# Small inputs at the head of ScalarE's queue, x and the first slab alone on the sync queue, bias rows copied after the first group

## What was changed

`norm_col` and `w_dt` are loaded first on ScalarE's queue, then the two inputs of the bias rows, `ident`, and six further small inputs. The sync queue has group 0 of x, the first slab, and groups 1 to 5. The one semaphore becomes four. ScalarE splits `w_dt` and prepares group 0 before it copies the bias rows, and it stores these itself. VectorE scales `qk_col` after group 1.

```diff
@@ sync
             load_x(0)
-            sp.dma_start(w_dt[:, :, :], io["w_dt"]).then_inc(consts_in, 16)
             load_w(1)
-            for name, out in (("norm_col", norm_col[:, :]), ("qk_col", qk_col[:, :]), ("conv_wT", cw[:, :, :]), ("conv_bT", cb[:, :]),
-                              ("head_ones", head_ones[:, :]), ("windowT", window[:, :, :]), ("ident", ident[:, :]), ("skip_col", skip[:, :])):
-                sp.dma_start(out, io[name]).then_inc(consts_in, 16)
-            load_x(2)
-            load_x(4)
-            sp.wait_ge(tab_copied, ROW_PARTS)
-            sp.dma_start(scr["rows"], rows).then_inc(tab_stored, 16)
+            for L in range(1, NL):
+                load_x(L)
@@ scalar
-            act.dma_start(relb[:, :], io["rel_bias1"]).then_inc(table_in, 16)
-            act.dma_start(onehot, io["onehot"]).then_inc(table_in, 16)
-            for L in (1, 3, 5):
-                region, at, n = LOADS[L]
-                src = at + (KV if region == "F" else 0)
-                act.dma_start(raw_of(region)[:, :, at:at + n], io["xT"][:, :, src:src + n]).then_inc(x_in[L], 16)
+            act.dma_start(norm_col[:, :], io["norm_col"]).then_inc(first_in, 16)
+            act.dma_start(w_dt[:, :, :], io["w_dt"]).then_inc(first_in, 16)
+            act.dma_start(relb[:, :], io["rel_bias1"]).then_inc(onehot_in, 16)
+            act.dma_start(onehot, io["onehot"]).then_inc(onehot_in, 16)
+            act.dma_start(ident[:, :], io["ident"]).then_inc(ident_in, 16)
+            for name, out in (("qk_col", qk_col[:, :]), ("conv_wT", cw[:, :, :]), ("conv_bT", cb[:, :]),
+                              ("head_ones", head_ones[:, :]), ("windowT", window[:, :, :]), ("skip_col", skip[:, :])):
+                act.dma_start(out, io[name]).then_inc(consts_in, 16)
...
+            act.wait_ge(first_in, 32)
+            high_w(0)
+            prepare(0)
             for i in range(ROW_PARTS):
                 act.wait_ge(tab_made, i + 1)
                 act.copy(rows[:, i * ROW_W:(i + 1) * ROW_W], (banks + [y_bank])[i][0:H, 0:ROW_W]).then_inc(tab_copied, 1)
-            act.wait_ge(consts_in, 16 * 9)
-            high_w(0)
-            prepare(0)
+            act.wait_ge(tab_copied, ROW_PARTS)
+            act.dma_start(scr["rows"], rows).then_inc(tab_stored, 16)
+            act.wait_ge(consts_in, 16 * 6)
             high_w(1)
@@ tensor
-            pe.wait_ge(table_in, 32)
+            pe.wait_ge(onehot_in, 32)
...
-            pe.wait_ge(consts_in, 16 * 9)
+            pe.wait_ge(ident_in, 16)
@@ vector
-            dve.wait_ge(consts_in, 16 * 9)
-
-            dve.tensor_scalar(qk_col[:, 0:1], qk_col[:, 0:1], HD ** -0.5, None, ALU.mult).then_inc(cleared, 1)
+            dve.wait_ge(first_in, 32)
@@ vector, after group 1
                 if L == 1:
+                    dve.wait_ge(consts_in, 16 * 6)
+                    dve.tensor_scalar(qk_col[:, 0:1], qk_col[:, 0:1], HD ** -0.5, None, ALU.mult).then_inc(cleared, 1)
                     dve.wait_ge(tab_made, ROW_PARTS)
```

More of the change, by code:

```diff
@@ L304, in project @@
         XT, NEW = (sums, k_turn), tiny
-        consts_in, table_in, ones_set, cleared = sem("consts_in"), sem("table_in"), sem("ones_set"), sem("cleared")
+        first_in, ident_in, consts_in, onehot_in, ones_set, cleared = sem("first_in"), sem("ident_in"), sem("consts_in"), sem("onehot_in"), sem("ones_set"), sem("cleared")
         tab_made, tab_copied, tab_stored, tab_spread = (sem(f"tab_{n}") for n in ("made", "copied", "stored", "spread"))
```

## The program it belongs to

```python
h = _rmsnorm(x, norm_w)
proj = h @ w_in                       # q | k | v | g | z | xBC | dt
q = _rmsnorm(q, q_norm_w); k = _rmsnorm(k, k_norm_w)
bias = rel_bias[_t5_bucket(...)]      # spread over queries and keys
...
a = o_attn * silu(g)
s = _rmsnorm(y_ssd * silu(z), ssd_norm_w)
return x + concat([a, s]) @ w_out
```

## Baseline

| | |
|---|---|
| time, median of 3 runs | 1154.1 us (1150.01 to 1157.19) |
| profiled execution | 1155.15 us, span 1153.3 us |
| spans of the 8 cores | 1125.1 to 1153.3 us |
| busy share TensorE / VectorE / ScalarE | 84% / 47% / 31% |
| busy TensorE, VectorE, ScalarE from 20 to 30 us | 0 / 0 / 2.59 us |
| data moved in the first 40 us | 173, 305, 286 and 223 GB/s in each 10 us |

### One profiled run, no edit

The page is one execution under the profiler, slowest core; times in us unless marked ns, Lnnn a source line. Parts: engine busy times, 40 slices in busy tenths (PEclk is TensorE's granted clock), DMA queues, the critical chain, the costliest instruction groups (busy, mean ns, idle before and its releaser), DMA issues. The chain is left out here.

```text
span 1153.3 us, 17740 instructions; the slowest of 8 cores (1125.1 to 1153.3 us)
## 1 busy us (share of the span) xinstructions
PE 968.8 (84%) x6971; PEld 925.1 (80%) x6971; DVE 542.3 (47%) x1169; ACT 360.7 (31%) x613; POOL 142.9 (12%) x210
## 2 busy tenths in 40 slices
PE   2578589899999999899999999999063999986497
PEld 0357589799999999799999999999063998974497
DVE  0886545656454654633333333332241565636543
ACT  1653512413232223323333333332120343421231
POOL 0111000000000000033333333332200000000100
PEclk9988799998888888889999999999565898975589
DMA  9300141310331020324355355231498698922034
GB/s 255 129 1 1 52 110 29 95 50 3 76 94 42 6 74 19 106 87 114 116 157 149 97 151 163 80 113 55 118 243 242 154 220 223 294 58 74 19 131 126
DMA packets 75715, 124.72 MB, mean 108 GB/s; under 512 B 13040, under 2 KB 61984, under 8 KB 72290
## 3 DMA queue, kind: packets, MB, share of 16 engines
q1 hardware_dynamic: 72426, 119.67, 37.1%
q10 hardware_dynamic: 3208, 3.93, 1.2%
HBM read 98.23 MB, written 34.29 MB: 115 GB/s over the span
## 5 line engine op out<-in xcount | busy, mean ns | idle before, releaser
L869 PE MATMUL bank<-p_K_hi,p_w_hi 128*128 128x258 f32 (+5 forms) x592 | 195.2, 330 | 25.0 <-issue 10.8
L869 PE MATMUL bank<-p_w_hi,p_K_hi 128*128 128x256 f32 (+1 forms) x704 | 203.5, 289 | 0.0
L869 PE MATMUL bank<-p_w_hi,p_K_lo 128*128 128x256 f32 (+1 forms) x704 | 199.4, 283 | 0.0
L869 PE MATMUL bank<-p_w_lo,p_K_hi 128*128 128x256 f32 (+1 forms) x704 | 199.4, 283 | 0.0
L869 PE MATMUL bank<-p_K_lo,p_w_hi 128*128 128x258 f32 (+5 forms) x592 | 190.9, 323 | 0.0
L869 PE MATMUL bank<-p_K_hi,p_w_lo 128*128 128x258 f32 (+5 forms) x592 | 190.7, 322 | 0.0
L869 PEld LDWEIGHTS bank<-p_K_hi,p_w_hi 128*128 128x128 f32 (+1 forms) x592 | 120.2, 203 | 29.8 <-issue 18.6
L869 PEld LDWEIGHTS bank<-p_w_lo,p_K_hi 128*128 128x128 f32 (+1 forms) x704 | 131.5, 187 | 0.0
L869 PEld LDWEIGHTS bank<-p_w_hi,p_K_lo 128*128 128x128 f32 (+1 forms) x704 | 131.4, 187 | 0.0
L869 PEld LDWEIGHTS bank<-p_w_hi,p_K_hi 128*128 128x128 f32 (+1 forms) x704 | 131.4, 187 | 0.1
L869 PEld LDWEIGHTS bank<-p_K_hi,p_w_lo 128*128 128x128 f32 (+1 forms) x592 | 120.2, 203 | 3.5 <-issue 1.9
(11 more groups left out here) (269 smaller groups left out, 1739.4 us busy)
## 6 DMA issues: line engine op xcount, KB each, us to landing
p_w_raw<-w_slabs SPq DMA_DIRECT2D x26, 1024.0 KB, 6.2
a_k_high<-kT SPq DMA_DIRECT2D x32, 336.0 KB, 6.9
a_table<-bias SPq DMA_DIRECT2D x16, 545.5 KB, 9.9
ahead_w_lo_raw<-w_outT SPq DMA_DIRECT2D x16, 512.0 KB, 4.5
kT<-p_k_hi SPq DMA_DIRECT2D x8, 673.0 KB, 10.0
kT<-p_k_lo SPq DMA_DIRECT2D x8, 673.0 KB, 10.7
a_k_low<-kT SPq DMA_DIRECT2D x16, 336.0 KB, 8.6
v_all<-p_v_sb SPq DMA_DIRECT2D x8, 640.0 KB
```

The source lines that it names most:

```text
L869: last = pe.matmul(out, left, right, start=k == 0 and i == 0, stop=k == KT - 1 and i == 2)
```

## On the chip

Run time went down by 1.1%.

The kernel after takes 1143.0 us (median of 20 runs) against 1153.9 us for the kernel before (median of 20 runs): 10.9 us less. The ratio is 0.9892, with a 95% interval of 0.9872 to 0.9912, which is 10 to 15 us of 1154.

A forecast was written before the change was run, and what follows sets the result against it. The prediction took the start to be bound by the last of nine small loads, and later groups by VectorE and TensorE. Its sum was 1154.1 - 19.5 (earlier square) + 0.5 (bias copies) = 1135 us, range 1126 to 1145.

The forecast's parts named there:

- the two terms that set the start: Before the first square: group 0's landing and ScalarE's issuing of ten loads, each put at about 11 us.
- the wait for the last of nine small loads: At the start: VectorE idle to 30.5 us, ScalarE waiting 7.9 us; removing it moves the square to about 11, gaining 19.5 us.
- group 0 should land near 11 us: First load of x: with small loads about 1.95 MB, at 1.73 MB in 10 us, then 3.05 MB in ten.
- ScalarE's issuing was put at about 11 us: ScalarE's queue before its first wait: ten loads to issue, estimated to take about 11 us.
- the copies of the bias rows hide between group 0 and the slab: ScalarE's five copies before the first slab's split: 2 us, mostly hidden behind VectorE's work on group 0; 0.5 us charged.
- the shift carries to the end: After the start: each group is bound by VectorE and TensorE, so the 19.5 us gained should carry to the end.
- Group 1 arrived in time: Second group of x: needed near 26 us, 14.7 us after the square; 4.5 MB moved by about 19 us.
- The way to the other side: Later stages give 20 us back through clock or transfers; ScalarE's wait for six constants holds the slab, 3 us: 1157 us.

## Review

### Why the prediction was right in direction and range, and wrong in size

The forecast was 1135 us, from a gain of 19 us. The kernel took 1143.0 us beside 1153.9 us: a gain of 10.9 us, inside the range of 1126 to 1145 us but little over half of the forecast size. The range held by its width: neither of the two terms that set the start came near the 11 us given for it.

**The main cause is the earlier start of the work on group 0 of x, and it has two halves: the wait for the last of nine small loads is gone, and ScalarE comes to group 0 sooner.** The first square starts at 20.2 us instead of 30.8 (medians of the 8 cores), 10.6 us earlier, and the kernel gains 10.9 us. The first half is the one forecast. In the kernel before, VectorE and ScalarE waited for the last small load (skip_col) until 30.5 us on the slowest core, though group 0 had landed at 0.74 + 16.6 = 17.3 us. For ScalarE this wait was 4.6 to 7.9 us on the 8 cores, a median of 5.5 us. The prediction did not price the second half by itself: ScalarE had been issuing later groups of x until 21.4 us and then copied the bias rows until 24.6 us, where it now issues until 18.5 us and copies afterwards. Both halves are needed. With only the semaphore divided in the kernel before, the start was 25.3 us, since issuing and copies still took ScalarE until 25.2 us. With the new places and order but ScalarE waiting for all nine loads again, it was 26.6 us, since the last small load landed only then (28.0 us on the slowest core). The times of these two kernels (1148.1 us beside 1150.2, and ratio 0.9973 with an interval of 0.9928 to 1.0019) can't be told from no gain; the starts in the traces carry this point, the times don't contradict it. Of the three engines only VectorE began with the wait for the nine loads in the kernel before: TensorE made the bias products first and ScalarE copied them. And one of the nine, w_dt, was issued ahead of the first slab and not behind it.

**The step that failed: "group 0 should land near 11 us".** It landed at 19.4 us on the slowest core and at a median of 19.0 us over the 8 cores, where it had been 19.4 us before the change: the change did not bring it earlier. The sum had divided group 0 and the small loads, about 1.95 MB, by the rates of the kernel before, as if nothing queued behind group 0 took bytes from it, and as if these rates held in the new order.

- *Traffic behind it.* By 19.4 us the core had moved about 3.7 MB (123 GB/s for 10 us, 259 GB/s for 9.4 us), nearly twice what group 0 and the small loads are. The first slab is 1.05 MB, so bytes of it and of at least the next group went ahead of group 0's last ones. With the sync engine waiting until group 0 had landed before it issued anything else, the start moved from 20.2 to 14.3 us and the kernel took 1131.8 us beside 1150.2 us (ratio 0.9837, 0.980 to 0.9874). How much such traffic costs varies: in four executions with it behind group 0 this landed at medians of 15.7 to 19.0 us, in the two without it at 14.2 and 14.3 us.
- *The rate.* Even then group 0 landed near 14 us and not 11. On the slowest cores the first 10 us moved 173 GB/s in the kernel before and 130 GB/s in that experiment, at engine shares of 0.75 and 0.69. Why the rate was lower is open.

The Trainium skill's page "DMA: Bandwidth & Descriptors", section "Two DMAs through the same engine are not ordered", says that the descriptors of one queue on one DMA engine start in order but are pipelined. The landings do not contradict that here: group 0, at the head of its queue, still landed ahead of the slab behind it (19.4 and 22.3 us), but the head of the queue was no promise of an early landing.

**The second step that failed, hidden behind the first: ScalarE's issuing was put at about 11 us.** It took until 20.4 us on the slowest core (a median of 18.5) for eleven loads (the prediction counted ten), up to 2.8 us for one, and a table load and the split of w_dt add 1.5 us. On five of the 8 cores it was the last bound, on three group 0 was. With six of the loads moved to the sync queue, ScalarE was through at 5.1 us, yet the start came at 18.9 us, after 10.7 us of waiting for group 0. Most of it isn't a cost of its own either. With nothing queued behind group 0, the same eleven loads were issued by 12.0 us. The larger part of both misses has one root, the megabytes that the sync engine queues behind group 0. The section "Issuing engines are not separate DMA queues" of the same page calls the time to initiate a DMA usually small beside the DMA. Here the load of head_ones, 1 KB, held ScalarE for 2.8 us of the 10.3 us from issue to landing, and the eleven loads held it for 19.6 us, so it was not small, and the measurement decides.

**Right: the copies of the bias rows hide between group 0 and the slab.** The prediction charged 0.5 us for them; the measured cost is nil. From the square to the first product it is 12.5 us before and after, and to the sum of group 1 14.65 and 14.64 us. Their new place is a part of the gain, which the prediction left out. The onehot now lands at 17.1 us instead of 6.9 on the slowest core, and copies ahead of group 0 would wait for the products made from it. With the copies put back there, the square came 0.1 us behind the last copy on every core, at 21.8 us, though group 0 had landed at 15.7 us (medians).

**Right: the shift carries to the end.** At the split of the second slab the kernel after is 10.0 us ahead, and the gain is 10.9 us. With six loads moved off ScalarE it is 12.2 us ahead there and 12 us by time (ratio 0.9894, 7 to 17 us). With nothing queued behind group 0 it is 14.9 us (112.4 to 97.5) and 18 to 19 us by time (14 to 23 us). Behind the first square its four slowest cores lost 4 us to the wait for group 1. With the bias rows copied first, 9.0 us at that point stood against 0 to 7 us by time; most of these runs had a granted clock of 0.88 on their slowest core instead of 0.90, and the two that had 0.90 took 1131.0 and 1134.4 us beside 1146.1 us. Group 1 arrived in time, as forecast: on the slowest core it landed at 28.5 us and ScalarE squared it at 32.7 us.

**The way to the other side did not come.** Its sum is off by one: 1135 with 20 and 3 us added is 1158, not 1157. It had transfers or the clock giving the gain back, and ScalarE's wait for six constants holding the slab. That wait took nothing: after the copies ScalarE idled 0.47 us before the slab's split. Only where the loads stayed on the sync queue and the wait was divided did it hold the slab, for 3.55 us.

### What to carry to other kernels

A semaphore that counts all small inputs makes the first instruction wait for the slowest of them; give what the first step needs its own semaphore, and clear the way of the engine that makes this step, both together, since each alone gave about half of the 10.6 us. What waits for a late input, as the copies of the bias rows for the onehot, goes behind the first step. What is queued behind the first large transfer takes bytes from it and slows the other queue's issues: holding it back until the first group had landed moved the start by up to another 5.9 us. The price was a wait for the second group, which in the profiled execution hid on four cores (1.1 to 2.5 us) and cost some 4 us on the four slowest (4.8 to 5.7 us). An engine that computes first should issue few transfers ahead of that, and the cost of issuing is read from the traces at the same load of the DMA engines, not at an idle one.

### What the runs showed of the hardware

- The time that an issue holds its engine hangs on the traffic of the other queue: the load of cb (6 KB) held ScalarE 2.10 us while the sync queue had megabytes outstanding, and 0.45 us at the same point of the kernel (10 us) with only the rest of group 0 outstanding there. From 2.4 to 10 us, with more of group 0 outstanding, each load held it for 1.6 to 2.3 us there too.
- A transfer at the head of its queue lands later for what is queued behind it: group 0 landed 18.7 us after its issue with others behind it, and 14.6 us with none. Over the cores of three executions with the same transfers behind it, it took 14.0 to 20.4 us, and over those of the two with none 11.4 to 14.6 us.
- The engines can be nearly all busy at half the bytes: with nothing queued behind group 0 they were 94% busy at 128 GB/s from 6 to 8 us, and 99% busy at 282 GB/s from 8 to 10 us. The reason is open; with six of the small loads off ScalarE the first 10 us moved 130 GB/s all the same.
